# Memory rows turned behind AV and weighed behind GA, MV moved beside GA, and GA's whole sample row summed on VectorE

### What is the reference?

```python
h = rmsnorm(x, g_norm)
a_u, a_v, a_z, b_q, b_k, b_v, b_gd, b_z, c_q, c_z, gl = split(h @ w_in)        # every block 1024 wide, or a half, or 16
vn = layernorm(gelu(a_v)); out_a = gelu(a_u) * spatial_mix(vn) * silu(a_z)
o, S = gla(b_q, b_k, b_v, b_gd);  out_b = rmsnorm(o) * gn_g * silu(b_z)
mk, mv = split(rmsnorm(mem) @ w_mem_kv)                                       # prompt: computed; sample: a given cache
out_c = softmax(c_q @ mk.T * C_HD ** -0.5) @ mv * silu(c_z)
gates = sigmoid(gl + b_gate)                                                  # GA, GB, GC
y = rmsnorm(x + (sum over i of gates[i] * (out[i] @ w_branch[i])) @ w_out)    # PA, PB, PC, then OUT
```

### Which lines change?

The eight turns go behind AV's units, and their results to other homes in SBUF; the four weighings go behind GA 0 to 3; MV's chunks stand between GA's, on the other pair of PSUM banks; AV's activated rows move from `ra` to `mkv`; all eight units of GA are summed on VectorE. The loads of `lng` and `lnb` wait for an earlier event.

```diff
-ROWS_TURNED = {("GB", 5): 0, ("AZ", 4): 1, ("AZ", 5): 2, ("MK", 4): 3, ("MK", 5): 4, ("GB", 6): 5, ("GB", 7): 6, ("AZ", 6): 7}
+ROWS_TURNED = {("AV", j): j for j in range(8)}
-WEIGHED = {("PB", 5): (0, 1), ("AU", 6): (2,), ("AU", 7): (3,)}
+WEIGHED = {("GA", 0): (0,), ("GA", 1): (1,), ("GA", 2): (2,), ("GA", 3): (3,)}
-GROUPS = [... ("AU", "PB"), ("AV", "MV", "GC"), ("GA",),
+GROUPS = [... ("AU", "PB"), ("AV", "GC"), ("GA", "MV"),
+GA_LAST = [("GA", 2), ("GA", 3)]
+CHUNKS = [chunk for chunk in CHUNKS if chunk not in GA_LAST]
+CHUNKS[CHUNKS.index(("MV", 3)) + 1:CHUNKS.index(("MV", 3)) + 1] = GA_LAST
-               ("GA", 0): (("GA", 0), ("GA", 1), ("GA", 2)), ("GA", 5): (("GA", 3), ("GA", 4))}
-SUMMED["BZ"], SUMMED["GA"] = tuple(range(6)), tuple(range(5))
+SUMMED["BZ"] = tuple(range(6))
-PAIRS = (("Q", "CQ", "V", "AZ", "PB", "MV", "GA", "PA"), ("BZ", "CZ", "GB", "AU", "GC", "PC", "OUT"))
+PAIRS = (("Q", "CQ", "V", "AZ", "PB", "GA", "PA"), ("BZ", "CZ", "GB", "AU", "GC", "MV", "PC", "OUT"))
-        av, avs = ra[:, 0:D], ra[:, D:D + QW]
+        av, avs = mkv[:, M_B + D:M_B + 2 * D], mkv[:, M_B + 2 * D:M_B + 2 * D + QW]
+        ident_r = w_hi[:, 1, MT * MEM:MT * MEM + P]
+        rows_parts = ((rows_hi[:, 0, :], rows_hi[:, 1, :]), (w_hi[:, 2, :], w_lo[:, 2, :]))
...
# GpSimd
-            pool.wait_ge(sem("rows_done"), TURNS + KT // 2)
+            pool.wait_ge(sem("msum_ready"), 1)
             pool.dma_start(lng, lng_in.broadcast_to([P, D])).then_inc(sem("ln_loaded"), 16)
...
# ScalarE, hooks
                 if name == "AU" and n == 0:
+                    act.wait_ge(unit_done, AT["MK", 7] + 1)
+                    A(ident_r, ident, ACT.Copy)
-                if name == "AV" and n % 2:
+                if name == "MV" and n % 2 == 0:
                     slice_high(n // 2)
-                if name == "GC" and n == 7:
+                if name == "MV" and n == 7:
                     act.wait_ge(unit_done, AT["MV", KT - 1] + 1)
-                if name == "GA" and n == 2:
+                if name == "GA" and n == 5:
                     act.wait_ge(sem("branch_turned"), 2)
...
# TensorE, memory_rows, turn_memory, weigh_rows, hooks
+                pe.wait_ge(sem("rows_read"), TURNS + n // 2 + 1)
+                b = 2 * PAIR["MV"]
...
                 if j == 0:
-                    pe.wait_ge(sem("o_root"), 1)
-                    pe.wait_ge(sem("bias_high"), 1)
+                    pe.wait_ge(lo_done, SPLITS[NUNITS] + MT)
+                if j == 1:
+                    pe.wait_ge(sem("ocs_ready"), 1)
...
                 if pair == 0:
-                    pe.wait_ge(lo_done, SPLITS[NUNITS] + MT)
+                    pe.wait_ge(sem("av_read"), 2)
+                    pe.wait_ge(sem("rows_read"), TURNS)
...
-                if name == "GA" and n == 1:
+                if name == "GA" and n == 5:
                     pe.wait_ge(sem("ocs_ready"), 1)
                     read_out(pe, "MV")
...
# VectorE, row_add and hooks
-                    earlier_there = {..., "GA": "AV", "PC": "GA"}
+                    earlier_there = {..., "GA": "PB", "PC": "AV"}
-                if name == "GC" and n == 7:
+                if name == "MV" and n == 7:
                     dve.wait_ge(unit_done, AT["MV", KT - 1] + 1)
```

More of the change, by code:

```diff
@@ L69 @@
     BLOCKS[_name] = 4
-GROUPS = [("K",), ("Q",), ("BZ",), ("CQ",), ("CZ",), ("V",), ("GB", "AZ", "MK"), ("AU", "PB"), ("AV", "MV", "GC"), ("GA",),
+GROUPS = [("K",), ("Q",), ("BZ",), ("CQ",), ("CZ",), ("V",), ("GB", "AZ", "MK"), ("AU", "PB"), ("AV", "GC"), ("GA", "MV"),
           ("PC",), ("PA",), ("OUT",)]
@@ L194, in bass_rows_step @@
         A_SIZE = KT * XW + 3 * BH * XW + 3 * T + NT * MIXED + T
-        ((ra,), (xr_lo, _, at_lo, _), (mem_hi, mem_lo, _, rows_lo, _)) = overlay(
+        ((ra,), (xr_lo, _, at_lo, _), (mem_hi, mem_lo, _)) = overlay(
             [("ra", [P, A_SIZE], F32)],
@@ L199, in bass_rows_step @@
             [("mem_hi", [P, KT, MEM], F32R), ("mem_lo", [P, KT, MEM], F32R),
-             ("ahead_rows_lo", [P, KT * XW - 2 * KT * MEM], F32), ("rows_lo", [P, MT, D], F32R),
-             ("behind_mem", [P, A_SIZE - KT * XW - MT * D], F32)])
+                                         ("behind_mem", [P, A_SIZE - 2 * KT * MEM], F32)])
         A_KT = KT * XW
@@ L229, in bass_rows_step @@
         row_sum = {"PB": values_home, "BZ": mkv[:, 2 * KT * XW - D:2 * KT * XW], "CZ": mkv[:, 2 * KT * XW - D:2 * KT * XW], "AZ": late_sum, "AU": late_sum, "AV": later_sum, "GC": late_sum,
-                   "GA": later_sum, "PC": later_sum}
+                   "GA": values_home, "PC": later_sum}
         ones = sb("ones", [P, P])
@@ L256, in bass_rows_step @@
         rr_wide = piece(qe, BH * OWN, (NT, 2 * RANK))
-        ((cqt_pt,), (up_parts, gd_parts, _, ident_r, _)) = overlay(
+        ((cqt_pt,), (up_parts, gd_parts, _)) = overlay(
             [("cqt_pt", [P, 2 * WIDE], F32)], [("up_parts", [GPARTS, HALF], F32R), ("gd_parts", [GPARTS, XW], F32R),
-                                               ("ahead_ident", [P, WIDE - XW], F32), ("ident_r", [P, P], F32R), ("behind_ident", [P, P], F32)])
+                                               ("behind_gd", [P, 2 * WIDE - HALF - XW], F32)])
         cqt, pt = cqt_pt[:, 0:WIDE], cqt_pt[:, WIDE:2 * WIDE]
@@ L564, in rows_turned_out @@
                 act.wait_ge(sem("rows_done"), j + 1)
-                dst = (rows_hi, rows_lo)[j // 4]
-                A(dst[:, j // 2 % 2, j % 2 * HALF:(j % 2 + 1) * HALF], ps[:, 6 + j % 2, :], ACT.Copy).then_inc(sem("rows_read"), 1)
+                A(rows_parts[j // 4][j // 2 % 2][:, j % 2 * HALF:(j % 2 + 1) * HALF], ps[:, 6 + j % 2, :], ACT.Copy).then_inc(sem("rows_read"), 1)
             def probabilities_out():
@@ L630, in hooks @@
                 if name == "CQ" and n == 5:
-                    act.wait_ge(sem("con_loaded"), 16)
-                    A(ident_r[:, :], ident, ACT.Copy)
                     act.wait_ge(sem("bias_loaded"), 16 * 3 * STRIPS)
@@ L684, in hooks @@
                 if name == "AU" and n == 0:
+                    act.wait_ge(unit_done, AT["MK", 7] + 1)
+                    A(ident_r, ident, ACT.Copy)
                     act.wait_ge(sem("branch_turned"), 1)
                     turned_out(turned[:, 1, :], "branch_ready")
-                if name == "AV" and n % 2:
+                if name == "MV" and n % 2 == 0:
                     slice_high(n // 2)
-                if name == "GC" and n == 7:
+                if name == "MV" and n == 7:
                     act.wait_ge(unit_done, AT["MV", KT - 1] + 1)
-                    A(own_turned, ps[:, 1, 0:MEM], ACT.Copy).then_inc(pair_free[PAIR["MV"]], 1)
+                    A(own_turned, ps[:, 2 * PAIR["MV"] + 1, 0:MEM], ACT.Copy).then_inc(pair_free[PAIR["MV"]], 1)
                 if name == "PB" and n == 0:
@@ L767, in _ @@
             A(scratch, eps, ACT.Sqrt)
+            act.wait_ge(sem("vn_stored"), 16)
             for n, (cs, i) in enumerate(((slice(HALF, WIDE), 1), (slice(0, QW), 0), (slice(QW, HALF), 2))):
@@ L1009, in memory_rows @@
                     take_pair("MV")
+                pe.wait_ge(sem("rows_read"), TURNS + n // 2 + 1)
+                b = 2 * PAIR["MV"]
                 for j in range(2):
-                    prompt_rows(0, slice(j * CD, (j + 1) * CD), [weighed[:, n, (2 * j + half) * OWN:(2 * j + half + 1) * OWN] for half in range(2)],
+                    prompt_rows(b, slice(j * CD, (j + 1) * CD), [weighed[:, n, (2 * j + half) * OWN:(2 * j + half + 1) * OWN] for half in range(2)],
                                 [w[:, half, j * CD:(j + 1) * CD] for half in range(2)], start and j == 0, stop)
                 pe.wait_ge(lo_done, SPLITS[NUNITS] + MT + n // 2 + 1)
-                return three(ps[:, 1, 0:MEM], [p[:, 0, n * P:(n + 1) * P] for p in (w_hi, w_lo)], [p[:, n, :] for p in (mem_hi, mem_lo)],
+                return three(ps[:, b + 1, 0:MEM], [p[:, 0, n * P:(n + 1) * P] for p in (w_hi, w_lo)], [p[:, n, :] for p in (mem_hi, mem_lo)],
                              start, stop, weights_move=False)
@@ L1022, in chunk_rows @@
                 if start:
-                    pe.wait_ge(sem("rows_read"), TURNS + KT // 2)
+                    pe.wait_ge(sem("mk_read"), 4)
                 ins = None
@@ L1214, in turn_memory @@
                 for i in range(4):
-                    ins = MM(ps[:, 6 + j % 2, i * P:(i + 1) * P], src[:, j % 2 * 4 + i, m * P:(m + 1) * P], ident_r[:, :], start=True, stop=True,
+                    ins = MM(ps[:, 6 + j % 2, i * P:(i + 1) * P], src[:, j % 2 * 4 + i, m * P:(m + 1) * P], ident_r, start=True, stop=True,
                              skip_group_check=True)
@@ L1229, in weigh_rows @@
                         ins = three(ps[:, 4 + pair % 2, i * MEM:(i + 1) * MEM], [p[:, m, :] for p in (pt_hi, pt_lo)],
-                                    [p[:, m, d * P:(d + 1) * P] for p in (rows_hi, rows_lo)], m == 0, m == MT - 1)
```

(17 more changed lines are left out.)

### Where does the old version spend its time?

How to read it: one execution, slowest core, us unless ns; L and a number is a source line. 1 busy time by engine, 2 the same in 40 slices (tenths; PEclk the granted TensorE clock), 3 DMA queues, 4 the chain that set the end, 5 groups by cost and what they waited for, 6 DMA issues and landing times.

```text
span 299.0 us, 6357 instructions; the slowest of 8 cores (285.2 to 299.0 us)
## 1 busy us (share of the span) xinstructions
PE 283.6 (95%) x2726; PEld 169.2 (57%) x2726; DVE 197.4 (66%) x275; ACT 107.6 (36%) x182; POOL 42.8 (14%) x78
## 2 busy tenths in 40 slices
PE   8799999999999389999999999999999999999993
PEld 8699986333688254858494843653333333435551
DVE  0587617899924897998948049974965349695413
ACT  1567035988222457214317323032000125310032
POOL 0396019004200501001000000017000000000000
PEclk9999999999999978888888888888888888888998
DMA  6999999999999999999894653999999999899601
GB/s 150 300 348 336 281 310 218 328 334 342 326 296 339 334 312 339 337 302 312 293 320 146 241 182 139 298 301 290 302 343 347 338 346 350 249 333 334 243 2 36
DMA packets 21060, 84.28 MB, mean 282 GB/s; under 512 B 2636, under 2 KB 2680, under 8 KB 18984
## 3 DMA queue, kind: packets, MB, share of 16 engines
q1 hardware_dynamic: 17768, 73.57, 75.1%
q0 software_dynamic: 3184, 10.18, 11.2%
q10 hardware_dynamic: 80, 0.13, 0.1%
HBM read 82.75 MB, written 1.12 MB: 281 GB/s over the span
## 4 chain that ended last, share of the span: by engine, by line
PE 75%; DMA 19%; DVE 4%; issue 1%; ACT 0%; SPq 0%; DVEq 0%
PE ps L803 34%; PE ps L791 21%; PE ps L811 12%; DMA raw<-in_w_V 10%; DMA raw<-in_w_CQ 6%; DMA ra<-in_xt 3%; PE ps L1215 2%; PE ps L1083 1%; DVE mkv L1394 1%; DVE early L1394 1%; PE ps L1060 1%; PE ps L1167 1%; PE ps L1310 1%; PE ps L1062 0%; PE ps L850 0%
## 5 line engine op out<-in xcount | busy, mean ns | idle before, releaser
L803 PE MATMUL ps<-raw,xo 128*32 128x512 f32 (+1 forms) x576 | 76.4, 632 | 1.3 <-DMA raw<-in_w_CQ 1.2
L1394 DVE SCALAR_TENSOR_TENSOR ra<-raw,xs,ra 128x1024 f32<-128x1024 f32 x32 | 41.1, 1283 | 7.1 <-DMA raw<-in_w_GC 4.0
L803 PE MATMUL ps<-raw,turned 128*32 128x256 f32 (+1 forms) x384 | 35.0, 493 | 0.0
L803 PEld LDWEIGHTS ps<-raw,xo 128*32 128x32 f32 x576 | 16.4, 114 | 25.0 <-issue 17.0
L791 PE MATMUL ps<-mem_lo,w_hi 128*128 128x256 f32 x72 | 23.6, 328 | 0.2 <-DVE w_lo L1543 0.2
L1359 DVE TENSOR_TENSOR w_lo<-raw,w_hi 128x1024 fp32r<-128x1024 f32 x12 | 15.0, 1255 | 10.7 <-ACT w_hi L470 10.7
L791 PE MATMUL ps<-mem_hi,w_hi 128*128 128x256 f32 x72 | 21.9, 304 | 0.0
L791 PE MATMUL ps<-mem_hi,w_lo 128*128 128x256 f32 x72 | 21.9, 304 | 0.0
L1394 DVE SCALAR_TENSOR_TENSOR early<-raw,xs,early 128x1024 f32<-128x1024 f32 x14 | 18.0, 1283 | 5.0 <-DMA raw<-in_w_V 4.1
L803 PEld LDWEIGHTS ps<-raw,turned 128*32 128x32 f32 x384 | 12.7, 116 | 14.9 <-issue 8.7
L803 PE MATMUL ps<-raw,mkv 128*32 128x256 f32 (+1 forms) x320 | 19.9, 395 | 0.6 <-ACT mkv L537 0.6
(11 more groups left out here) (329 smaller groups left out, 487.7 us busy)
## 6 DMA issues: line engine op xcount, KB each, us to landing
raw<-in_w_BZ SPq DMA_DIRECT2D x4, 1024.0 KB, 34.8
raw<-in_w_CQ SPq DMA_DIRECT2D x4, 1024.0 KB, 17.0
raw<-in_w_CZ SPq DMA_DIRECT2D x4, 1024.0 KB, 17.4
raw<-in_w_V SPq DMA_DIRECT2D x4, 1024.0 KB, 28.2
raw<-in_w_GB SPq DMA_DIRECT2D x4, 1024.0 KB, 10.8
raw<-in_w_AZ SPq DMA_DIRECT2D x4, 1024.0 KB, 8.6
raw<-in_w_MK SPq DMA_DIRECT2D x4, 1024.0 KB, 8.5
raw<-in_w_AU SPq DMA_DIRECT2D x4, 1024.0 KB, 8.1
```

Of the source, the lines that this page charges most:

```text
L803: ins = MM(ps[r0:r0 + REP, b, cols], left[half][:, part * REP:(part + 1) * REP], right[half], start=start, stop=stop, skip_group_check=True)
L1394: V.scalar_tensor_tensor(out=sums, in0=w, scalar=x, in1=sums, op0=ALU.mult, op1=ALU.add).then_inc(row_summed, 1)
```

### How long did it take before?

| what | value |
| --- | --- |
| time, median of 3 (lowest, highest) | 300.7 us (300.46, 301.58) |
| profiled execution: time; span of its slowest core | 300.79 us; 299.0 us |
| spans of cores 0 to 7 | 296.8, 295.5, 285.2, 285.6, 295.7, 299.0, 289.1, 285.7 us |
| their granted TensorE clocks | 0.886, 0.894, 0.999, 0.992, 0.890, 0.890, 0.988, 0.987 |
| slowest core (5), busy share: TensorE, VectorE, ScalarE, GpSimd | 95%, 66%, 36%, 14% |
| slowest core, 130 to 200 us and 210 to 270 us | TensorE busy 10.00 of every 10 us, clock 0.81 |
| slowest core, 200 to 210 us | TensorE busy 9.76 of 10 us, clock 0.81 |
| slowest core, 210 to 250 us | DMA busy share 1.00 to 1.04, 321 to 345 GB/s |
| slowest core, 270 to 280 us | TensorE busy 10.00 of 10 us, clock 0.90 |
| the chain that ended last | TensorE 75%, DMA 19%, VectorE 4% |

### What did the forecast say?

TensorE was taken to bound the kernel, at a granted clock of 0.81: 300.7 - 1.6 + 1.6 + 3.0 + 0.4 = 304.1, less 0.5 for the later clock rise, gave 303.6 us, range 300.0 to 306.5.

### What happened to the run time?

The edit cost 2.6% of the run time.

The changed kernel takes 308.89 us (median of 10, 303.01 to 318.38) against 301.55 us for the kernel before, timed beside it (median of 10, 299.57 to 302.62): ratio 1.0263, 95% interval 1.0215 to 1.0311 (the two medians alone give 1.024). The forecast was 303.6 us with a range up to 306.5.

What follows compares the result with a forecast made beforehand.

Steps and rivals of the forecast that it cites:

- The wait where AU's sums are joined: At AU's join, moving turns and weighings brings TensorE forward past VectorE's sums, so TensorE waits about 1.6 us.
- The wait at MV's first unit: Behind GA 0 and 1, TensorE waits about 3.0 us for MV's low part: a 4.3 us chain against 1.2 of work.
- The wait at MV 2: At MV 2, the same handover as at MV's first unit, without the root, costs perhaps 0.4 us.
- Matmuls of the sample row: On TensorE, sample-row matmuls of three GA units are removed, 0.53 us each, 1.6 us in all.
- The sum took a wait for its length: Over the whole kernel, TensorE's new waits were added as 1.6, 3.0 and 0.4 us, reaching 304.1 us.
- Rest as a gain: As TensorE rests, the clock is granted above 0.81 for longer, giving pauses back: 299.2 us; faster by over 0.5%: 0.17.
- The rise near 275 us, 0.5 us back: Late in the kernel, work pushed past the clock's rise near 275 us runs faster, say 0.5 us back.

### Why was the prediction wrong?

The direction was right: 303.6 us were forecast and 308.89 us measured, beyond the upper end of 306.5. The main cause of the measured loss is that the new order makes TensorE, the engine that bounds, stop twice and, in the profiled execution's slowest core, work at about half clock behind each stop: 5.2 us of new waits and 3.7 us of slow work.

The two profiled executions (the slowest core of each) can be laid side by side between equal points of the program, 124.0 to 266.1 us before and 123.0 to 273.9 us after. TensorE took 8.7 us more there: 5.0 us of waits (the 5.2 less an old one of 0.2), 3.7 us of slow work, less 1.6 us of removed matmuls, and 1.6 us in small pieces, of which the eight turns make 0.6 and the four weighings 0.3. The core shown had been 0.9 us ahead before anything changed, and 0.9 us came back at the end, which leaves the 6.9 us by which the span grew.

- **The wait where AU's sums are joined.** The forecast was 1.6 us (its own terms, 5.6 in hand less 7.1, make 1.5), because the weighings leave the stretch and TensorE gains 7.1 us on VectorE's sums. Measured on the held cores: 1.9 us. Right.
- **The wait at MV's first unit.** The forecast was 3.0 us, for copy, table load, root, reciprocal, pass and low part in a row. Measured 3.1 us; the copy took 0.60 us, the table load 1.28, the root 0.30, the pass 1.29, the low part 0.43. With the root and the pass moved behind MV 1 the wait was 0.45 us on cores at full clock. Right.
- **The wait at MV 2.** Forecast 0.4, measured 0.3 us on the held core.
- **Matmuls of the sample row.** The forecast was 1.6 us. They are gone from the trace. With this part of the change made alone, held cores ended 1.0 us lower (8 cores against 16, not clear of their spread), and nothing was gained where no core was held.
- **The sum took a wait for its length: this step failed.** It stood in 300.7 - 1.6 + 1.6 + 3.0 + 0.4 with no term for what comes behind a wait. The granted clock there was 0.65 and 0.52 for 4.5 us, and 0.50 for 5.7 us, with 0.81 before and after. It stretched 3.2 us of work to 4.7 and 3.5 us to 5.7: 3.7 us, the largest part of the 5.3 us by which the forecast was short; another 0.9 us is that the kernel before measured 301.55 us this time and not 300.7. On cores at full clock, with matmuls on ones put into the second pause, the clock stayed at 1.00 and the work behind took 3.2 instead of 5.7 us, though the chain to the low part was unchanged. The Trainium skill, page "TensorE: Matmul & The Clock Gate", section "HAM oscillation — how this bites in real kernels", tells of a kernel whose every wait for weights brings the half clock for the work behind it. The trace agrees at the second wait, with 0.50 behind it on all eight cores, and at the first on five of eight: on the three others a wait of 1.9 us left the clock at 0.81. So 1.5 of the 3.7 us was not certain to come.
- **The price stood in the trace of the kernel before.** Its own wait of 5.0 us for the sums of V, at 101 to 106 us on the slowest core, was followed by 3.5 us at a granted clock of 0.54. The forecast did not use it.
- **Rest as a gain.** The strongest way to the other side had pauses paid back by a clock above 0.81. The clock went the other way, to 0.5. The 299.2 us given for it does not follow either if the wait of 1.6 us stays: 300.7 - 1.6 + 1.6 less 0.5 makes 300.2.
- **The rise near 275 us, 0.5 us back.** Right in kind and somewhat larger. The clock rose near 277.5 us in the changed kernel and near 275 us in the kernel before, and the work between the same two points of the program took 4.4 us instead of 5.3 us: 0.9 us back.

How large the loss is hangs on the clock that the chip grants. Where all cores ran near 0.98 the changed kernel was 0.59% slower (interval 0.31 to 0.88%). A core at full clock waited 9.0 us for late loads in the kernel before; in the changed one these waits are gone and the new pauses stand in their place. Cores held at 0.81 stood 6.0 us higher there, but these are four cores of one execution; the 2.6% of the first measurement, in which every execution of the changed kernel had held cores, is the firmer sign.

What stays open: on held cores the edits gained more than the sum of wait and half clock gives. With later joins and a later root they ended at 292.6 us against 298.4 of the kernel before, where about 1.5 us less than the kernel before was the most expected. The traces taken of these edits have no held core, and their held cores are 6 to 20 for each kernel on another chip than the changed kernel's, so whether the chip, the start and end of the stretch at 0.81 or a third effect made this was not settled.

### What carries over to other kernels?

Where TensorE bounds, price a new wait as its length plus what half clock costs behind it: 1.5 to 2.5 us here where it came. It came behind every wait of 3.1 us or more and behind about half of those between 1.9 and 3.0 us, so the second kind belongs in the range and not in the sum. A wait that the kernel already has shows the price in its trace. Check a new order for each engine's lead: moving work off one engine alone eats the lead of another. A short chain (copy, table load, root, pass) that stands in program order ahead of what TensorE needs next belongs behind it (with this one edit the changed kernel took 1.45% less time, each set against the kernel before on its own chip, in executions without held cores), and a pause that stays can be filled with matmuls into a free bank, if they cover nearly all of it: with 0.6 us left the clock stayed, with 2.4 us left it fell on half of the cores.

### What did the runs show of the hardware?

The traces of all eight kernels, all cores, 95 to 270 us, have 254 TensorE waits of 1 us or more. Behind 115 waits of 1.0 to 1.8 us the granted clock never fell to half in the next 6 us; behind 95 waits of 3.1 us or more it always did; behind 44 waits of 1.9 to 3.0 us it did 21 times. One of 1.9 us was followed by 0.65 and 0.52 on one core and by 0.81 on another of the same execution, one of 3.04 us by 1.00. This is a count, and no run was made to find what decides. The length of the stretch at half clock varied too: behind waits of 4.2 us at the same join it lasted from about 3 to about 6 us on the eight cores of one execution.

Cores of one die are not granted the same: in the first profile cores 0 and 1 had a mean of 0.89 while cores 2 and 3 had 0.99, and on the two chips of the experiments no core was held at all in 7 of 14 and 16 of 23 executions of the kernel before. The Trainium skill, page "TensorE: Matmul & The Clock Gate", section "Part 1: The HAM clock gate", describes a current limiter that takes a whole die to 13/16 once three of its cores work densely; the level agrees (0.81), the whole die does not in these executions.
